# Gate and value projections in plain float32, 24 convolution taps on ScalarE, and three changes of order

### What does this kernel compute?

```python
u = rmsnorm(h, norm_g)
b_a, c_a, xin_a, z_a, val_b, gate_b, z_b, q_x, z_x, g_a, g_b, g_x = split(u @ w_in)

ya = (silu(z_a) * b_a * causal_dwconv3(c_a * xin_a)) @ w_out_a

yb = causal_dwconv31(val_b * sigmoid(gate_b)) + conv_b_b
yb = (silu(z_b) * silu(layernorm(yb))) @ w_out_b

k, v = split(rmsnorm(mem) @ w_kv)
yx = (silu(z_x) * attention(q_x, k, v)) @ w_out_x      # 4 heads, 256 memory rows

merged = sigmoid(g_a) * ya + sigmoid(g_b) * yb + sigmoid(g_x) * yx
out = rmsnorm(h + merged @ w_o, final_g)
```

### Which lines change?

- The chunks of gate 1 to 3 and val 1 to 3 are no longer split. They are multiplied in plain float32, as gate 0 and val 0 are, in PSUM banks that alternate. The sigmoid reads the projection straight from PSUM, and the product with val does too. Fifty-six chunks are split instead of 62.
- ScalarE multiplies 24 taps instead of 20: 192 products instead of 160 (24 taps x 8 blocks). VectorE has 56 own taps instead of 88 and 46 adds instead of 38.
- CHUNK_STEPS changes: 11 products and 4 own taps beside each chunk of gate and val (3 and 1 before), fewer own taps beside the chunks between them and later ones, and products up to the chunk v 0 1.
- VectorE finishes the long convolution behind the chunk v 0 1 instead of ahead of v 0 0, and TensorE takes the layer norm's mean behind value_part(1, 0) instead of ahead of it.
- At the end ScalarE rounds the first half of the merged rows once TensorE has turned it, without waiting for the two chunks of out_b 1.

```diff
 CHUNK_AT = {chunk: c for c, chunk in enumerate(CHUNK_ORDER)}
 
 
-WHOLE = ("c_a", "x_a")
-WHOLE_CHUNKS = [("gate", 0, 0), ("val", 0, 0)]
-SPLIT_CHUNKS = [c for c, chunk in enumerate(CHUNK_ORDER) if chunk[0] not in WHOLE and chunk not in WHOLE_CHUNKS]
+WHOLE = ("gate", "val", "c_a", "x_a")
+SPLIT_CHUNKS = [c for c, (kind, _, _) in enumerate(CHUNK_ORDER) if kind not in WHOLE]
 SPLIT_AT = {c: m for m, c in enumerate(SPLIT_CHUNKS)}
 
 
@@ -88,7 +87,7 @@
 
 
 
-ACT_TAPS = 20
+ACT_TAPS = 24
 CONV_HALVES = 2
 HALF_KB = KB // CONV_HALVES
 ACT_PRODUCTS = ACT_TAPS * HALF_KB
@@ -97,8 +96,8 @@
 PRODUCT_SLOTS = 4
 
 CONV_FROM = CHUNK_AT["val", 0, 1]
-CHUNK_STEPS = {"gate": (3, 1), "val": (3, 1), "g_a": (3, 2), "z_b": (3, 2), "k": (9, 5), "c_a": (7, 5), "x_a": (7, 5),
-               "z_a": (3, 2), "b_a": (3, 2), "q": (3, 1), "v": (6, 3)}
+CHUNK_STEPS = {"gate": (11, 4), "val": (11, 4), "g_a": (3, 0), "z_b": (3, 0), "k": (8, 3), "c_a": (7, 3), "x_a": (7, 3),
+               "z_a": (2, 0), "b_a": (2, 0), "q": (3, 0), "v": (4, 2)}
...
         x_std = sbuf("x_std", [P, WIN], at=at + aligned(KB * WIN * 4))
         x_rstd = sbuf("x_rstd", [P, WIN], at=at + aligned(KB * WIN * 4) + aligned(WIN * 4))
+        val_scaled = sbuf("val_scaled", [P, PAIR, WIN], at=at + aligned(KB * WIN * 4) + 2 * aligned(WIN * 4))
...
                 ("out_b", 0): 2, ("out_b", 1): 3, ("o", 0): 4}
 
...
@@ -524,20 +512,16 @@
             act.wait_ge(x_summed, 1)
             act.activation(x_std[:], x_mean_square, ACT.Sqrt, bias=eps[:]).then_inc(x_root, 1)
             act.wait_ge(u_done, 1)
-            act.activation(u_parts[:, :, 0:WIN], u[:], ACT.Copy).then_inc(u_hi_done, 1)
+            act.activation(u_hi[:], u[:, :, HALO:WIN], ACT.Copy).then_inc(u_hi_done, 1)
 
             def gate_pair(j, ahead):
                 past(pair_at("gate", j), ahead)
-                if j >= 1:
-                    act.wait_ge(gate_scaled, j)
-                    act.activation(gate_low[:], split_pair_banks("gate", low_columns), ACT.Copy).then_inc(gate_low_done, 1)
-                act.wait_ge(gate_scaled, j + 1)
-                act.activation(gate[:], gate[:], ACT.Sigmoid).then_inc(gate_done, 1)
-
-            def val_pair(j, ahead):
-                past(pair_at("val", j), ahead)
-                act.wait_ge(glu_done, j)
-                act.activation(val[:], split_pair_banks("val", low_columns), ACT.Copy).then_inc(val_low_done, 1)
+                if j == 0:
+                    act.wait_ge(gate_scaled, 1)
+                if j >= 2:
+                    act.wait_ge(glu_done, j - 1)
+                act.activation(gate[:, j % 2, :, :], pair_bank("gate", j) if j else gate[:, 0, :, :],
+                               ACT.Sigmoid).then_inc(gate_done, 1)
...
             gate_pair(0, 1)
             past(pair_at("val", 0), 1)
             gate_pair(1, 1)
-            val_pair(1, 1)
+            past(pair_at("val", 1), 1)
             row_past("g_a", 0, 0, 2)
             gate_pair(2, 2)
             row_past("g_a", 0, 1, 2)
             gate_a_rows(0)
-            val_pair(2, 2)
+            past(pair_at("val", 2), 2)
             row_past("g_a", 1, 0, 2)
...
             gate_a_rows(1)
             mem_round(range(KB // 2, KB))
-            val_pair(3, 3)
+            past(pair_at("val", 3), 3)
...
@@ -698,10 +682,8 @@
             act.activation(sig_g_b[:, half(1)], one_bank("g_b", 1), ACT.Sigmoid).then_inc(g_b_done, 1)
             for n in range(2):
                 tile_past("out_x", n)
-            for n in range(2):
-                tile_past("out_b", n)
-                if n == 0:
-                    round_to(end_of("out_b", 1) + 2)
+            tile_past("out_b", 0)
+            round_to(end_of("out_b", 1) + 2)
             for n in range(2):
                 act.wait_ge(merged_turned, n + 1)
                 act.activation(flat(merged_hi, n), turn[:, n, :], ACT.Copy).then_inc(merged_hi_done, 1)
@@ -796,33 +778,23 @@
             dve.wait_ge(xt_gained_done, KB)
             dve.tensor_tensor(u[:], xt_gained[:], x_rstd[:].unsqueeze(1).to_broadcast([P, KB, WIN]),
                               ALU.mult).then_inc(u_done, 1)
-            dve.wait_ge(u_done, 1)
-            low_part(u_parts[:, :, WIN:2 * WIN], u[:], u_parts[:, :, 0:WIN], u_hi_done, 1, u_lo_done)
             x_rstd_pair = x_rstd[:].unsqueeze(1).to_broadcast([P, PAIR, WIN])
             dve.wait_ge(chunk_done, pair_at("gate", 0) + 1)
-            dve.tensor_tensor(gate[:], pair_bank("gate", 0), x_rstd_pair, ALU.mult).then_inc(gate_scaled, 1)
+            dve.tensor_tensor(gate[:, 0, :, :], pair_bank("gate", 0), x_rstd_pair, ALU.mult).then_inc(gate_scaled, 1)
+            dve.wait_ge(u_done, 1)
+            low_part(u_lo[:], u[:, :, HALO:WIN], u_hi[:], u_hi_done, 1, u_lo_done)
+            split_to(pair_at("val", 0))
             dve.wait_ge(chunk_done, pair_at("val", 0) + 1)
-            dve.tensor_tensor(val[:], pair_bank("val", 0), x_rstd_pair, ALU.mult).then_inc(val_done, 1)
-
...
-            glu_product(0)
-
-            def sum_gate(j, ahead):
-                past(pair_at("gate", j), ahead)
-                dve.wait_ge(glu_done, j)
-                dve.wait_ge(gate_low_done, j)
-                dve.tensor_tensor(gate[:], split_pair_banks("gate", rounded_columns), gate_low[:],
-                                  ALU.add).then_inc(gate_scaled, 1)
+            dve.tensor_tensor(val_scaled[:], pair_bank("val", 0), x_rstd_pair, ALU.mult).then_inc(val_scaled_done, 1)
+            dve.wait_ge(val_scaled_done, 1)
+            dve.wait_ge(gate_done, 1)
+            dve.tensor_tensor(glu[:, 0:PAIR, :], val_scaled[:], gate[:, 0, :, :], ALU.mult).then_inc(glu_done, 1)
 
             def glu_pair(j, ahead):
                 past(pair_at("val", j), ahead)
-                dve.wait_ge(val_low_done, j)
-                dve.tensor_tensor(val[:], split_pair_banks("val", rounded_columns), val[:], ALU.add).then_inc(val_done, 1)
-                glu_product(j)
+                dve.wait_ge(gate_done, j + 1)
+                dve.tensor_tensor(glu[:, PAIR * j:PAIR * j + PAIR, :], pair_bank("val", j), gate[:, j % 2, :, :],
+                                  ALU.mult).then_inc(glu_done, 1)
...
@@ -938,15 +910,15 @@
             rest_of_y_a(1)
             row_past("q", 1, 1, 2)
             rest_of_q(0)
+            row_past("v", 0, 0, 2)
+            rest_of_q(1)
+            row_past("v", 0, 1, 2)
+            rest_of_v(0)
             add_products(CONV_HALVES * ACT_PRODUCTS)
             taps(CONV_HALVES * OWN_TAPS)
             dve.wait_ge(tap_added, CONV_HALVES * ADDS)
             dve.wait_ge(conv_taps, CONV_HALVES * OWN_TAPS)
             dve.tensor_reduce(ln_sum[:], conv_b[:].rearrange("p c t -> p t c"), AX.X, ALU.add).then_inc(ln_summed, 1)
-            row_past("v", 0, 0, 2)
-            rest_of_q(1)
-            row_past("v", 0, 1, 2)
-            rest_of_v(0)
             split_to(CHUNK_AT["v", 1, 0] + 2)
             dve.wait_ge(scores_done, 1)
             dve.wait_ge(mem_scale_done, 1)
...
                 last.then_inc(chunk_done, 1)
 
-            def split_pair(kind, j):
-
-                c = pair_at(kind, j)
-                slot = SPLIT_AT[c] % HI_SLOTS
-                pe.wait_ge(hi_done, SPLIT_AT[c] + 1)
-                for at in range(KB):
-                    for b in range(PAIR):
-                        cols = slice((at * PAIR + b) * P, (at * PAIR + b + 1) * P)
-                        into = main[:, pair_banks[kind][0] + b, 0:2 * WIN]
-                        pe.matmul(into, w_hi[:, slot, cols], u_parts[:, at, :], start=at == 0, stop=False)
-                pe.wait_ge(lo_done, SPLIT_AT[c] + 1)
-                for at in range(KB):
-                    for b in range(PAIR):
-                        cols = slice((at * PAIR + b) * P, (at * PAIR + b + 1) * P)
...
             whole_pair("gate", 0)
             whole_pair("val", 0)
+            pe.wait_ge(u_done, 1)
+            whole_pair("gate", 1)
+            whole_pair("val", 1)
             pe.wait_ge(u_lo_done, 1)
-            pe.wait_ge(gate_scaled, 1)
-            split_pair("gate", 1)
-            pe.wait_ge(val_done, 1)
-            split_pair("val", 1)
             part("g_a", 0, 0)
-            pe.wait_ge(gate_scaled, 2)
-            split_pair("gate", 2)
+            pe.wait_ge(gate_done, 1)
+            whole_pair("gate", 2)
             part("g_a", 0, 1)
-            pe.wait_ge(val_done, 2)
-            split_pair("val", 2)
+            pe.wait_ge(glu_done, 1)
+            whole_pair("val", 2)
             part("g_a", 1, 0)
-            pe.wait_ge(gate_scaled, 3)
-            split_pair("gate", 3)
+            pe.wait_ge(gate_done, 2)
+            whole_pair("gate", 3)
             part("g_a", 1, 1)
-            pe.wait_ge(val_done, 3)
-            split_pair("val", 3)
+            pe.wait_ge(glu_done, 2)
+            whole_pair("val", 3)
             pe.wait_ge(g_a_done, 1)
             part("z_b", 0, 0)
 
```

(33 more changed lines are left out.)

### What did one profiled run look like?

How to read it: one execution, slowest core, us unless ns; L and a number is a source line. 1 busy time by engine, 2 the same in 40 slices (tenths; PEclk the granted TensorE clock), 3 DMA queues, 4 the chain that set the end, 5 groups by cost and what they waited for, 6 DMA issues and landing times.

```text
span 290.7 us, 4205 instructions; the slowest of 8 cores (286.2 to 290.7 us)
## 1 busy us (share of the span) xinstructions
PE 266.9 (92%) x1554; PEld 231.9 (80%) x1554; DVE 244.9 (84%) x299; ACT 217.3 (75%) x329; POOL 0.7 (0%) x6
## 2 busy tenths in 40 slices
PE   7799997789999999999983999999999999999792
PEld 7798896678998898998871788888888888888592
DVE  1545956999988999999999999788959999999684
ACT  3346939899998879498997695368898887776253
POOL 0000000000000000000000000000000000000000
PEclk9999999999999999999999699999999999999998
DMA  7999999999999999999999186434989999997001
GB/s 174 293 326 337 327 339 345 319 330 345 333 334 339 337 322 331 338 344 322 343 338 318 70 274 260 189 112 163 282 276 291 310 311 357 326 345 264 3 0 72
DMA packets 11540, 80.24 MB, mean 276 GB/s; under 512 B 1280, under 2 KB 1408, under 8 KB 2048
## 3 DMA queue, kind: packets, MB, share of 16 engines
q1 hardware_dynamic: 11520, 79.98, 82.3%
HBM read 79.45 MB, written 0.52 MB: 275 GB/s over the span
## 4 chain that ended last, share of the span: by engine, by line
PE 41%; DVE 7%; issue 2%; ACT 1%; DVEq 0%; ACTq 0%
PE main L1086 12%; PE main L1087 12%; PE main L1092 11%; DVE w_lo L768 2%; PE turn L1163 2%; DVE conv_b L741 1%; DVE conv_b L756 1%; PE main L1179 1%; PE main L1174 1%; PE main L1173 1%; DVE conv_a L861 1%; PE main L1313 0%; PE main L1314 0%; PE main L1315 0%; PE main L1284 0%
## 5 line engine op out<-in xcount | busy, mean ns | idle before, releaser
L768 DVE TENSOR_TENSOR w_lo<-raw,w_hi 128x2048 fp32r<-128x2048 f32 x62 | 140.6, 2285 | 11.5 <-ACT w_hi L502 11.3
L502 ACT ACTIVATE w_hi<-raw 128x2048 fp32r<-128x2048 f32 x62 | 117.4, 1907 | 14.2 <-PE main L1092 7.6
L1086 PE MATMUL main<-w_hi,u_parts 128*128 128x512 f32 x128 | 52.9, 413 | 1.3 <-ACT w_hi L502 1.3
L489 ACT ACTIVATE tap_products<-glu,param 128x128 f32<-128x128 f32 x152 | 47.8, 388 | 5.5 <-DVE conv_b L741 5.5
L1087 PE MATMUL main<-w_hi,u_parts 128*128 128x512 f32 x128 | 51.5, 402 | 0.0
L1092 PE MATMUL main<-w_lo,u_parts 128*128 128x512 f32 x128 | 35.9, 402 | 2.4 <-DVE w_lo L768 2.3
L1092 PEld LDWEIGHTS main<-w_lo,u_parts 128*128 128x128 f32 x128 | 23.6, 189 | 10.8 <-DVE w_lo L768 5.4
L1119 PEld LDWEIGHTS main<-u,raw 128*128 128x128 f32 x256 | 29.7, 191 | 0.6
L1119 PE MATMUL main<-u,raw 128*128 128x130 f32 x256 | 29.9, 275 | 0.0
L1086 PEld LDWEIGHTS main<-w_hi,u_parts 128*128 128x128 f32 x128 | 24.6, 193 | 6.3 <-ACT w_hi L502 1.5
L741 DVE TENSOR_TENSOR conv_b<-conv_b,tap_products 128x512 f32<-128x512 f32 x38 | 26.2, 688 | 3.6 <-DVE conv_b L741 2.6
(11 more groups left out here) (180 smaller groups left out, 363.2 us busy)
## 6 DMA issues: line engine op xcount, KB each, us to landing
raw<-weights SPq DMA_DIRECT2D x72, 1024.0 KB, 14.8
mem_cols<-mem_t SPq DMA_DIRECT2D x1, 1024.0 KB, 31.1
mem_rows<-mem SPq DMA_DIRECT2D x1, 1024.0 KB, 25.3
x_and_gains<-x_t SPq DMA_DIRECT2D x1, 640.0 KB, 5.8
x_res<-x_own SPq DMA_DIRECT2D x1, 512.0 KB, 10.4
final_gain<-final_g SPq DMA_DIRECT2D x1, 512.0 KB, 15.3
out<-out_rows SPq DMA_DIRECT2D x2, 256.0 KB, 2.2
param<-params SPq DMA_DIRECT2D x1, 148.0 KB, 15.1
```

What stands on the lines that cost most here:

```text
L489: act.activation(tap_products[:, g % PRODUCT_SLOTS, b, :], window, ACT.Copy, scale=weight).then_inc(tap_multiplied, 1)
L502: act.activation(w_hi[:, m % HI_SLOTS, :], raw[:, n % RAW_SLOTS, :], ACT.Copy).then_inc(hi_done, 1)
L768: dve.tensor_tensor(w_lo[:, n % RAW_SLOTS, :], raw[:, n % RAW_SLOTS, :], w_hi[:, m % HI_SLOTS, :].bitcast(F32), ALU.subtract).then_inc(lo_ ...
L1086: pe.matmul(into, rows_hi[:, at, rows], hi, start=at == 0, stop=False)
```

### How fast was the old version?

| what | before |
| --- | --- |
| median time, 3 runs | 290.23 us (290.18 to 290.56) |
| time of the profiled execution | 292.5 us |
| its span, slowest core (core 0) | 290.7 us |
| spans of the 8 cores | 286.2 to 290.7 us |
| TensorE (matmul) busy | 266.9 us, 92% |
| VectorE busy | 244.9 us, 84% |
| ScalarE busy | 217.3 us, 75% |
| VectorE in 60 to 160 us | 92.9 us busy |
| TensorE in 60 to 160 us | 90.8 us busy, 5 us of it the 155 to 160 us stretch with 0.24 |
| rests w_lo (L768, VectorE) | 62 of 2,285 ns |
| roundings w_hi (L502, ScalarE) | 62 of 1,907 ns |
| own taps (L756, VectorE) | 88, 25.6 us busy in all |
| adds of products (L741, VectorE) | 38 of 688 ns |
| products (L489, ScalarE) | 152, 47.8 us busy in all |
| granted TensorE clock, 160 to 165 us | 0.50 |
| granted TensorE clock, 180 to 200 us | 1.00 |
| weight traffic, 20 to 130 us | 324 to 341 GB/s, DMA share 0.98 to 1.00 |
| weight traffic, 180 to 200 us | 155 GB/s, DMA share 0.41 |

### What did the forecast say?

Weights were to set the pace up to 45 us, VectorE the end from 60 to 160, with TensorE never idle from 165 to 262. 290.2 - 2.4 - 8.9 - 1.2 = 277.7 us, stated as 278.8, range 274.5 to 284.5.

### Did it help?

Faster: a run takes 2.9% less time than it did.

| what | before | after |
| --- | --- | --- |
| median time | 290.39 us (290.18 to 292.73, 4 runs) | 282.56 us (282.07 to 283.12, 4 runs) |
| ratio | | 0.9713 (95% interval 0.966 to 0.9767) |
| time of the profiled execution | 292.5 us | 282.33 us |
| its span, slowest core | 290.7 us (core 0) | 280.6 us (core 7) |
| spans of the 8 cores | 286.2 to 290.7 us | 278.0 to 280.6 us |

The profiled execution of before was one of the longer ones, and its core 0 came to the first k chunk 4 us behind core 1. Executions in which one die ran at a lower clock than the other are left out of every comparison, so for three of the experiments only one or two remain. Stages are compared on core 1, whose spans (286.4 and 278.3 us) differ by 8.1 us, near the 7.8 us between the medians.

The account below looks back on a forecast made before the run.

Parts of the forecast that it names:

- this stretch 8.9 us: From 60 to 160 us, where VectorE sets the end: 8.9 us gained, three quarters of 11.8 us.
- the six rests: Work ahead of TensorE that the change takes away: six rests of 2.3 us, besides six roundings of 1.9 us.
- The idle time itself: TensorE's idle time from 60 to 160 us, put at 9.2 us, with 2.6 us more for the lowered clock.
- The prices of the two kinds of product were equal: A plain float32 pair of 158 columns takes about 4.4 us on TensorE, a split pair 4.4 us.
- Up to 45 us it let the weights set the pace: Start of the kernel: ScalarE waits until 43.26 us for raw data, and that stays.
- Ahead of the first k chunk it counted 2.4 us of gain: Behind 45 us, 3.4 us of waiting for rests falls away; with more products on ScalarE, 2.4 us gained.
- The 44 and 12 products of the prediction: ScalarE's products where the wait of 3.4 us for rests falls away: 44 now instead of 12.
- the strongest way to a slower kernel: Products ahead of each sigmoid and rounding delay w_hi of the k chunks beyond VectorE's saving; slower given 0.04.
- Its price of 291.5 us: Kernel time if a wait of 5 us at the k chunks, with its own clock drop, gives all back.
- From 165 to 262 us it gave the change nothing: TensorE is never idle from 165 to 262 us, so no gain there.
- For the end it counted 1.2 us: At the end the wait of 1.4 us for merged_lo goes nearly whole: 1.2 us gained.
- The 1.1 us that it took off: Allowance for gain lost to weights that come no earlier: 277.7 us by the sum became 278.8 us.

### Why was the prediction right in its direction and too hopeful in its size?

The main cause of the 7.8 us is that VectorE's backlog at the end of branch A is gone. Before the change TensorE waited 5.2 us for VectorE to gate the second half of silu(z_a) with b_a, and ran at a granted clock of 0.50 for some 5 us behind that; after it there is no such wait. On core 1 the path from the first k chunk to the first v chunk fell from 106.1 to 97.4 us, 8.7 us. The prediction gave this stretch 8.9 us, by counting three quarters of TensorE's idle time and of the clock loss there. With the six pairs alone in plain float32 the wait stayed at 5.2 us and the kernel took 288.96 us; with only the taps, their places and the convolution's end changed the wait was gone. With the pairs in plain float32, ScalarE's products as before the change and 32 of VectorE's own taps moved behind the first v chunks, the wait fell to at most 1.9 us. So VectorE's own taps in this stretch are the cause of the wait, as the prediction said, not the six rests.

That 8.7 us come so near 8.9 us is in part luck. On core 1 TensorE's idle time between the two chunks fell from 7.7 us to 0.6, more than the three quarters that were counted; the lower clock behind the new wait at the first k chunk took 1.6 us of it back. The idle time itself was read too high: from 60 to 160 us the trace of the kernel before has TensorE busy for 91.4 us and VectorE for 93.2, not 90.8 and 92.9, so TensorE is idle for 8.6 us and not 9.2 (0.45 us of the long wait lie behind 160 us), and three quarters would be 8.4 us.

The kernel was predicted at 278.8 us, in a range of 274.5 to 284.5, and took 282.56. The steps, one by one:

- The prices of the two kinds of product were equal, so TensorE gains nothing by plain float32: this held. In the changed kernel a gate pair takes 4.2 us from its start to the next chunk's, where nothing holds the next one up, and a split pair before the change 4.05 to 4.1. The Trainium skill, "FP8 and Floating Point Precision", section "TensorE Precision Notes", says that true FP32 takes four passes through the array. An estimate from it, 16 products of 158 columns in four passes at 2.4 GHz, is 4.2 us, and the trace agrees.
- Up to 45 us it let the weights set the pace: this held, as ScalarE waits for raw data until 41.44 us on core 7.
- Ahead of the first k chunk it counted 2.4 us of gain. This is the step that failed. On core 1 2.0 us are there one chunk earlier, but then TensorE waits 3.8 us for ScalarE, and the k chunk starts 1.7 us later than before: 4.1 us off. Its first half then runs at a lower clock, 5.4 us instead of 3.8, 1.6 us that are paid inside the next stretch. With only the pairs changed the term was right (2.2 us). What this term left out is the order on ScalarE: 45 products stand ahead of the rounding of the first k chunk, where 21 stood before, and mem_hi stands there too; and the ring of four product buffers makes ScalarE wait for VectorE's adds, which themselves wait behind a rest. (The 44 and 12 products of the prediction are those beside gate and val alone, and the last 11 of the 44 stand behind that rounding.) The prediction named such a delay as the strongest way to a slower kernel, and gave slower 4%; it came true in part. Its price of 291.5 us there does not follow from its terms: 278.8 us, a wait of 5 us and a clock loss like the old one's 2.6 us make 286.4. With 12 of the products, those beside the g_a chunks, moved to later chunks the kernel took 279.8 to 280.9 us, 2.4 us less by the ratios.
- From 165 to 262 us it gave the change nothing. On core 1 the way from the first v chunk to the first out_b chunk is 88.1 us instead of 87.1. About half of this 1 us comes with the later end of the convolution: with the old end put back the part from out_a to out_b takes 46.5 us, with the new one 47.0. There TensorE waits for one rest, that of the chunk g_x 0 1: its low products start 2.3 us behind its first, instead of 1.9. The other half is not explained. What the term did not see is how much hangs on that end: it has to move once products stand beside the v chunks, or 6.8 us are lost (below).
- "DMA has slack there" held: no wait of TensorE for weights is left but 0.3 us, at the first chunk.
- For the end it counted 1.2 us; it is 2.0 us on core 1, and with the wait for the last out_b chunks put back alone the kernel took 285.72 us, and this stretch 2.4 us longer. The term was sized by the first half's wait of 1.4 us; the wait of 0.5 us for the second half went with it.
- The 1.1 us that it took off for weights that come no earlier were taken for the wrong reason: no such wait came, and a miss of 4.1 us elsewhere used them up.

Sum on core 1, from the times before rounding: +1.7 - 8.7 + 1.0 - 2.0 = -8.1 us.

The parts of the change need each other. The pairs alone gave 2.3 us (by the ratio), the taps with their new places alone some 1.5 us, in a single execution, as ScalarE then had ten roundings beside 41 products and the k chunk came 8 us late. And taking as many own taps out of the stretch while leaving them to VectorE gave nothing: the 32 taps behind the first v chunks held up the layer norm's mean, for which TensorE waited 4.4 us, and the kernel took 291.0 and 291.2 us. With the change whole but the convolution's end where it was, ahead of the v chunks, VectorE came to the rest of q late, TensorE waited 5.0 us for it before the scores, and the kernel took 289.1 us.

### What carries over to other kernels?

Where a helper engine carries a backlog, moving its work later can just move the wait, as it did here; hand part of it to another engine, and let the other parts of a change make the room for that. When work is put beside chunks of an in-order engine, write down what stands behind it in the queue (here roundings and mem_hi) and which ring it fills, not only whether the stretch has enough free time. A wait that is taken away is priced with the waits that follow from it.

### What did the runs show of the hardware?

- A wait of TensorE in a busy stretch can cost more than itself. After 3.8 us the first half of the next k chunk took 5.4 us instead of 3.8; after 5.2 us the stretch behind ran at 0.50; with the products beside g_a gone, waits of 2.4 to 3.0 us were followed by a granted clock of 1.00 on three cores and of 0.77 to 0.89 on five, from 60 to 75 us. The shorter wait was not the safer one: 2.7 us on one core was followed by 1.00, 2.5 us on another by 0.89.
- ScalarE does not pass over an instruction that waits: for 2.44 us it stood at one product and the gate rows, mem_hi and the rounding that TensorE needed stayed behind it. The Trainium skill, "PSUM — Partial Sum Buffer", section "Engine vs sequencer instructions", calls the queues of ScalarE and VectorE strict FIFO; by that rule, the trace agrees.
- A split pair, 16 products of 316 and 16 of 158 columns, takes 4.05 us from its start to the next chunk's (32.73 to 36.78 us before the change), nearly as long as the plain float32 pair with 4.2 us. Its narrow products of 158 columns started 0.12 us apart (16 in 1.91 us), not in half the time of those of 316 columns (16 in 2.47 us).
